# Spreading two thirds of the adaLN modulation matvecs over the input-projection phase

**Profiler page.** How to read it: one execution, slowest core, us unless ns; L and a number is a source line. 1 busy time by engine, 2 the same in 40 slices (tenths; PEclk the granted TensorE clock), 3 DMA queues, 4 the chain that set the end, 5 groups by cost and what they waited for, 6 DMA issues and landing times. The chain is left out here.

```text
span 12039.7 us, 188861 instructions; the slowest of 8 cores (12004.5 to 12039.7 us)
## 1 busy us (share of the span) xinstructions
PE 10218.1 (85%) x70630; PEld 5322.6 (44%) x70630; DVE 2595.3 (22%) x6630; ACT 5434.9 (45%) x6495; POOL 390.4 (3%) x667
## 2 busy tenths in 40 slices
PE   0199998645888888888888888699999999999998
PEld 0144444322555555555555555344444444444443
DVE  0112222274222222222222222201111111111111
ACT  0122223124988888888888888501011111101110
POOL 0011111100000000000000000000000000000000
PEclk9899999856999999999999999899999999999999
DMA  9744455301121212111100000144544444454543
GB/s 130 142 133 128 133 139 151 104 18 50 31 49 31 49 31 49 27 40 22 40 13 21 3 3 3 63 163 150 181 159 169 164 164 163 164 179 150 178 165 142
DMA packets 326745, 1171.90 MB, mean 97 GB/s; under 512 B 31056, under 2 KB 113232, under 8 KB 301600
## 3 DMA queue, kind: packets, MB, share of 16 engines
q1 hardware_dynamic: 273888, 907.62, 22.8%
q0 software_dynamic: 51968, 252.21, 10.5%
HBM read 1201.21 MB, written 201.80 MB: 117 GB/s over the span
## 5 line engine op out<-in xcount | busy, mean ns | idle before, releaser
L270 ACT ACTIVATE pt<-pbS,bB 128x1024 bf16<-128x1024 f32 x3840 | 3956.8, 1196 | 129.5 <-PE pbS L263 121.3
L260 PE MATMUL pb<-vbt,pt 128*128 128x129 bf16 x32768 | 2792.9, 230 | 174.8 <-DVE accS L274 115.4
L260 PEld LDWEIGHTS pb<-vbt,pt 128*128 128x128 bf16 x32768 | 1995.7, 101 | 1242.6 <-issue 1242.6
L263 PE MATMUL pbS<-qbt,kbt 64*128 64x512 bf16 x8192 | 1704.7, 400 | 413.0 <-ACT pt L268 132.1
L263 PE MATMUL pbS<-h,w 128*128 128x512 bf16 x8960 | 1961.6, 379 | 16.6 <-ACT h L270 16.6
L263 PEld LDWEIGHTS pbS<-h,w 128*128 128x128 bf16 x8960 | 877.0, 98 | 1075.2 <-issue 19.3
L263 PE MATMUL pbS<-ffT,wd 128*128 128x512 bf16 x4576 | 1004.3, 379 | 1.0 <-DVE ffT L278 1.0
L263 PEld LDWEIGHTS pbS<-qbt,kbt 64*128 64x128 bf16 x8192 | 507.4, 93 | 1031.7 <-issue 961.0
L268 ACT ACTIVATE sg<-pbS 128x512 f32<-128x512 f32 x280 | 167.2, 597 | 1701.4 <-PE pbS L263 1701.3
L268 ACT ACTIVATE sqs<-xt 128x512 bf16<-128x512 f32 x256 | 161.2, 630 | 1572.7 <-DVE xt L274 1572.7
L263 PEld LDWEIGHTS pbS<-ffT,wd 128*128 128x128 bf16 x4576 | 447.7, 98 | 541.1 <-issue 1.5
(11 more groups left out here) (109 smaller groups left out, 6013.3 us busy)
## 6 DMA issues: line engine op xcount, KB each, us to landing
w<-w_gate_bf SPq DMA_DIRECT2D x352, 512.0 KB, 3.2
w<-w_up_bf SPq DMA_DIRECT2D x352, 512.0 KB, 3.2
wd<-w_down_bf SPq DMA_DIRECT2D x128, 1408.0 KB, 6.0
wb<-w_in_bf SPq DMA_DIRECT2D x138, 512.0 KB, 4.2
xs<-xT SPq DMA_DIRECT2D x32, 2048.0 KB, 16.4
w<-w_o_bf SPq DMA_DIRECT2D x128, 512.0 KB, 4.0
wa<-w_ada POOLq DMA_DIRECT2D x96, 512.0 KB, 8.3
wv<-w_in_bf SPq DMA_DIRECT2D x16, 2048.0 KB, 19.1
```

The costliest lines, as they stand in the source:

```text
L260: fn = lambda e, o=out, l=lhsT, r=rhs, a=start, b=stop: e.matmul(o, lhsT=l, rhs=r, start=a, stop=b, skip_group_check=True)
L263: fn = lambda e, o=out, l=lhsT, r=rhs, a=start, b=stop: e.matmul(o, lhsT=l, rhs=r, start=a, stop=b)
L270: fn = lambda e, o=out, i=in_, f=func, s=scale, b=bias: e.activation(out=o, in_=i, func=f, bias=b, scale=s)
```

**Timings so far.**

- time, median of 2 runs: 12113.52 us (12032.0 to 12195.04)
- the profiled execution's own time: 12041.47 us
- its span, slowest core: 12039.7 us
- PE busy: 10218.1 us (85%)
- DVE busy / ACT busy / POOL busy: 2595.3 (22%) / 5434.9 (45%) / 390.4 us (3%)
- idle time of PE before the `wa` matmuls: 432.7 us
- 200 to 300 us: PE busy, granted clock, DMA share: 18.12 us, 1.00, 1.04
- 486 to 600 us: the same: 17.01 us, 0.71, 0.39
- 900 to 1200 us: the same: 281.82 us, 0.96, 0.46
- 900 to 1200 us: DVE, ACT, POOL busy: 64.41, 82.11, 45.85 us

**Reference program.**

```python
mod = jnp.einsum('bd,de->be', jax.nn.silu(c), w_ada[l]) + b_ada[l]
sh1, sc1, g1, sh2, sc2, g2 = jnp.split(mod[:, None, :], N_MOD, axis=-1)
h = rms_norm(x, norm1_gain[l]) * (1.0 + sc1) + sh1
proj = jnp.einsum('bsd,de->bse', h, w_in[l])
...
out_a = rms_norm(windowed_gqa(qa, ka, va, a_sink[l], slopes_a), a_out_gain[l])
...
od = diff_attention(qd, kd, vd, lam, slopes_b)
out_b = (rms_norm(od, diff_subln_gain[l]) * (1.0 - lam_init)).reshape(b_, s_, B_WIDTH)
mix = jnp.einsum('bse,ed->bsd', jnp.concatenate([out_a, out_b], axis=-1), w_o[l])
x = x + g1 * mix
h2 = rms_norm(x, norm2_gain[l]) * (1.0 + sc2) + sh2
ff = jax.nn.silu(jnp.einsum('bsd,df->bsf', h2, w_gate[l])) * jnp.einsum('bsd,df->bsf', h2, w_up[l])
x = x + g2 * jnp.einsum('bsf,fd->bsd', ff, w_down[l])
return rms_norm(x, final_gain)
```

**Change tried.** The first phase computes 32 of the 96 chunks (`sh1` and `sc1`). The other 64 are put in a list; in the projection one is taken from it after each item, and one last entry adds the bias and forms `G2`. A chunk's DMA and its matmuls are recorded together. The first phase's tiles stay allocated through the projection, there is no barrier between the two phases, and the projection uses six banks, as `pb0` holds the matvec's sums.

```diff
--- before.py
+++ after.py
@@ -287,7 +287,9 @@
             act(out, in_, AF.Ln, reads=list(reads) + ["epsb"], writes=writes, bias=epsb[:, 0:1], scale=scale)
             act(out, out, AF.Exp, reads=writes, writes=writes, scale=-0.5)
 
-        with contextlib.ExitStack() as st:
+        st0 = contextlib.ExitStack()
+        st = st0
+        if True:
             c_f = sbt(st, "c_f", [128, KC], F32)
             c_bf = sbt(st, "c_bf", [128, KC], BF16)
             bada = sbt(st, "bada", [128, 96], F32)
@@ -321,16 +323,25 @@
             S.op("dve", lambda e: e.memset(epsb[:], EPS), writes=["epsb"])
             act(c_bf[:], c_f[:], AF.Silu, reads=["c_f"], writes=["c_bf"])
             pm = banks[0]
-            for ec in range(96 if "B" not in SKIP else 0):
+
+            def ada_chunk(ec):
                 w = wa[ec % 3]
                 wk = "wa%d" % (ec % 3)
                 dma("pool", w[:], w_ada[ec], writes=[wk])
                 for kc in range(KC):
                     mm(pm[:, ec:ec + 1], w[:, kc, :], c_bf[:, kc:kc + 1], kc == 0, kc == KC - 1,
                        reads=[wk, "c_bf"], writes=["pb0"])
-            tt("dve", mod[:], pm[:, 0:96], bada[:], ALU.add, reads=["pb0", "bada"], writes=["mod"])
+
+            for ec in range(32):
+                ada_chunk(ec)
+            tt("dve", mod[:, 0:32], pm[:, 0:32], bada[:, 0:32], ALU.add, reads=["pb0", "bada"], writes=["mod"])
             stt("dve", G1[:], mod[:, 16:32], 1.0, n1[:], ALU.add, ALU.mult, reads=["mod", "n1"], writes=["G1"])
-            stt("dve", G2[:], mod[:, 64:80], 1.0, n2[:], ALU.add, ALU.mult, reads=["mod", "n2"], writes=["G2"])
+            ada_q = [(lambda ec=ec: ada_chunk(ec)) for ec in range(32, 96)]
+
+            def ada_fin():
+                tt("dve", mod[:, 32:96], pm[:, 32:96], bada[:, 32:96], ALU.add, reads=["pb0", "bada"], writes=["mod"])
+                stt("dve", G2[:], mod[:, 64:80], 1.0, n2[:], ALU.add, ALU.mult, reads=["mod", "n2"], writes=["G2"])
+            ada_q.append(ada_fin)
             tt("dve", lp[:, 0, :], lq[:, 0, :], lq[:, 1, :], ALU.mult, reads=["lq"], writes=["lp"])
             tt("dve", lp[:, 1, :], lq[:, 2, :], lq[:, 3, :], ALU.mult, reads=["lq"], writes=["lp"])
             S.op("dve", lambda e: e.reduce_sum(out=ls[:], in_=lp[:], axis=AX.X), reads=["lp"], writes=["ls"])
@@ -348,7 +359,12 @@
                 dma("sp", dbg[:, 112:128], G2[:], reads=["G2"])
                 dma("sp", dbg[:, 129:137], esink[:], reads=["esink"])
                 dma("sp", dbg[:, 137:139], ls[:], reads=["ls"])
-            S.emit()
+            p1_on = stop_after >= 1 and "1" not in os.environ.get("KNOPH", "")
+            if not p1_on:
+                while ada_q:
+                    ada_q.pop(0)()
+                S.emit()
+                st0.close()
 
         if stop_after >= 1 and "1" not in os.environ.get("KNOPH", ""):
             with contextlib.ExitStack() as st:
@@ -374,7 +390,7 @@
                     xk, qk, rk = "xs%d" % i, "sq%d" % i, "rs%d" % i
                     dma("sp", x_[:], xT[:, :, t0:t0 + 256], writes=[xk])
                     act(q_[:], x_[:], AF.Square, reads=[xk], writes=[qk])
-                    bk, bkey = nextbank()
+                    bk, bkey = nextbank(6, 1)
                     for kc in range(KC):
                         mm(bk[:, 0:256], ones[:], q_[:, kc, :], kc == 0, kc == KC - 1, reads=[qk, "ones"], writes=[bkey])
                     rstd_ops(r_[:], bk[:, 0:256], 1.0 / D, reads=[bkey], writes=[rk])
@@ -398,7 +414,7 @@
                     cnt["w"] += 1
                     w, wk = wb[i], "wb%d" % i
                     dma("sp", w[:], w_in_bf[cc], reads=["cw_in%d" % (cc // 4)], writes=[wk])
-                    bl = [nextbank() for _ in tgs]
+                    bl = [nextbank(6, 1) for _ in tgs]
                     for kc in range(KC):
                         for j, tg in enumerate(tgs):
                             mm(bl[j][0][:, :], w[:, kc, :], hT[hb][:, kc, tg * 512:(tg + 1) * 512], kc == 0, kc == KC - 1,
@@ -461,10 +477,15 @@
                         if e8 + 1 < 8 and nxt < 4 and wi % 2 == 1:
                             subgroup(e8 + 1, nxt)
                             nxt += 1
+                        if ada_q:
+                            ada_q.pop(0)()
                     while e8 + 1 < 8 and nxt < 4:
                         subgroup(e8 + 1, nxt)
                         nxt += 1
+                while ada_q:
+                    ada_q.pop(0)()
                 S.emit()
+            st0.close()
 
         if stop_after >= 2:
             with contextlib.ExitStack() as st:
```

**Effect.** The edit cost 4.2% of the run time.

The time after stands to the time before as 1.0422, 95% interval 1.0392 to 1.0452: the change makes the kernel 4.2% slower. The profiled execution took 12536.08 us (span 12534.5 us) against 12041.47 us before (12039.7 us).

The account below looks back on a forecast made before the run. The prediction took DMA as the first bound (TensorE waiting for adaLN weights), then TensorE's in-order stream in the projection. 700 us cost minus 250 us saved, 450 us slower from runs near 12040 us, gave 12480 us, range 12300 to 12700.

Parts of the forecast that it names:

- Nothing is prefetched, in spite of three buffers: In the projection, each deferred load is issued only after the item's stores, so TensorE stands still about 9 us a chunk.
- The way out that the forecast named for the other side: In the projection, weight loads leave before the item's end: 64 us cost against 250 saved, kernel about 11900 us.
- The clock after the pauses: In the projection, TensorE's clock is low after each wait, so 32 matmuls take 8.92 instead of 7.07 us, 1.9 us more.
- The small matmuls: In the projection, each deferred chunk's 16 small matmuls take 1 us of TensorE.
- What the normalisation blocks give back: In the projection, a normalisation block in eleven of the gaps, and vanishing waits for squares, give back about 70 us.
- The gain of the head: Before the projection, 64 chunks removed save 200 us and 50 of the head's 112 us go, together 250 us.
- The sum: Whole kernel: 700 us cost in the projection minus 250 us saved ahead of it, 450 us slower.
- The base: Whole kernel: the 450 us are counted from runs near 12040 us, giving 12480 us, range 12300 to 12700.

**Why the direction was right, and which figures were off.**

**The main cause.** The kernel is 4.2% slower because each of the 64 deferred weight chunks is loaded at the place where it is used. GpSimd issues the load behind the stores of the item (mostly 32 matmuls of 512 columns) that TensorE has just ended, and TensorE's next instruction needs it. TensorE waited 572 us for these loads in the projection, and its clock fell in the pauses, which cost another 111 to 124 us; the projection took 720.6 us longer, against 217 us won ahead of it. With the same loads at the same places and only the matmuls moved one item later, the kernel took 11968 us instead of some 12540 us, and two items later 11933 us, where the kernel before took 12038 and 12051 us.

**Nothing is prefetched, in spite of three buffers: right.** The forecast was a standstill of about 9 us a chunk, from the evacuation, the issue of two stores and of the load, and a landing in 5.9 to 8.3 us. Measured were 8.9 us in the mean (572.4 / 64), with loads landing in 6.6 us in the median. The way out that the forecast named for the other side, a load that leaves before the item's end, did not occur: all 64 chunks made TensorE wait.

**The clock after the pauses: right in size.** Forecast were 1.9 us a chunk. TensorE's busy time in the projection rose by 147 us, of which the small matmuls are 23 to 36 us: 1.7 to 1.9 us a chunk are left for the clock. In one item after an 8 us pause the granted clock was 0.52 for the first 4.5 us and 1.00 after them. The rows below show that item by its two halves, and then the next item's matmuls: at first they start 0.43 us apart, later 0.22 us.

```profile
608.00:612.50 4.50, 4.50 (x22) 1.72 (x20) 0.00 (x0) 0.00 (x0) 0.00 (x0) 0.52 0.00 0
612.50:617.00 4.50, 4.50 (x23) 1.96 (x20) 0.00 (x0) 0.00 (x0) 0.00 (x0) 1.00 0.00 0
```

```profile
628.13 0.63 PE L263 MATMUL pb<-hT,wb 128*128 128x512 bf16 x1
628.56 0.63 PE L263 MATMUL pbS<-hT,wb 128*128 128x512 bf16 x1
...
630.29 0.38 PE L263 MATMUL pbS<-hT,wb 128*128 128x512 bf16 x1
630.51 0.38 PE L263 MATMUL pb<-hT,wb 128*128 128x512 bf16 x1
```

These are 1.2 and 2.4 GHz: the Trainium skill (TensorE: Matmul & The Clock Gate, Wait — 56ns, not 53.3ns?) gives 426.7 and 215.7 ns between the starts of two such matmuls at the two levels, and the trace agrees (427 and 216 ns in the mean over the two parts of the item that these lines are from).

**The small matmuls: over-sized.** The forecast had 1 us for each chunk's 16 matmuls. They are busy for 0.56 us, and with the deferred loads left out and only these matmuls kept, the projection was 33 us longer than with neither, 0.5 us a chunk.

**What the normalisation blocks give back: wrong.** The forecast let the normalisation blocks (the squares, sums and scaling of the next 256 tokens) in eleven of the gaps, and waits for squares that vanish, give back about 70 us. The gaps with a block are indeed short (eleven waits of 0.2 to 3.3 us), some 80 us less than eleven ordinary waits of 8.7 us. But fourteen other waits are 13 to 18 us long, some 92 us more than ordinary ones. In each of the fourteen SyncE had just issued a large load of the projection (2 MB of `xs`, or 1 to 4 MB of `wv`), and the chunk's load took 11.8 us in the mean from its issue to its use, where 6.3 us are ordinary. Six were also issued late, 3.6 to 6.2 us after the item's end instead of 2.3. Five of these items follow a block and are evacuated late, as ScalarE first does the block's 16 activations. One of them in the timeline; the item's last matmul had ended at 433.7 us:

```profile
434.58 0.55 SPq L255 DMA_DIRECT2D xs<-xT  x1
...
437.29 0.54 POOL L255 DMA_DIRECT2D wa<-w_ada  x1
...
448.09 0.56 PE L263 MATMUL pbS<-c_bf,wa 128*128 128x1 bf16 x16 [14.36 <-DMA wa<-w_ada]
```

With each deferred load cut to a sixteenth, fourteen waits of 10 to 16 us were left, again each with such a large load issued just before. That the large load is what holds the chunk's load up is argued from this, as no run moved it. The waits for squares did not vanish either: 125.3 us in the body, against 125.6 us before.

**The gain of the head: over-sized.** Forecast were 200 + 50 = 250 us, measured 217 us. The 64 chunks left the first phase as said (188 us). But the projection's head, 112 us from the last matvec to the first projection matmuls, fell only to 82 us. The wait for the first load of `xs` and its squares fell from 36.3 to 7.0 us, while the chain of four normalisation blocks, of which only two have buffers ahead, stayed as it was: waits of 15.8 us three times, and 12.5 us at the end.

**The sum: 45 us short.** Forecast were 450 us more, measured 495 us on the profiled executions. The projection took 720.6 us longer, 11.3 us a chunk, where 12 us a chunk (768 us) were forecast before anything was given back. That is 47 us less, but the blocks' 70 us did not come, the head gave 33 us less, and the rest of the kernel was 8 us shorter.

**The base: the step that failed.** The stated 12480 us, with a range of 12300 to 12700 us, is this sum counted from runs near 12040 us. Over all runs the kernel before has a median of 12661 us, 621 us above that base, and the kernel after one of 13290 us, 590 us above the top of the range. The four executions of the change at the clock of the profiled one took 12525 to 12555 us, inside the range. A range for a median of all runs would have had to allow for the base itself moving by 5%, of which two runs 1.35% apart (12032 and 12195 us) gave only a hint. The median lies 5 to 6% above the fastest execution for both kernels, so this says nothing of the change; what makes it so, no run here shows.

**What to carry to other kernels.**

Work that is moved into a busy phase must bring its loads in ahead of the matmuls by more than the chain from issue to landing; recording load and use together in an in-order stream gives no prefetch, however many buffers there are. Count the chain with all that the issuing queue has before it, here the evacuation and the stores of the item just ended. A pause can cost TensorE more than its length, since the clock is low afterwards: here 1.5 us on top of 4.7 us, but nothing on top of 0.65 or 1.32 us. And look at what else is on the way: fourteen loads behind one of 1 to 4 MB made TensorE wait 13 to 18 us instead of 8.7 us.

**What the runs showed of the hardware that was not expected.**

- With each deferred load cut to a sixteenth, a pause of 4.66 us on TensorE was already enough for the next 32 matmuls to take 8.53 instead of 7.07 us, while with the matmuls one item later waits of 0.65 and 1.32 us left them at 7.07 us. In the projection a wait of 4.7 us thus costs 1.5 us more than its length.
- With the 64 loads kept and their matmuls left out, 64 MB of extra reads cost the projection only 37 us, while its DMA share rose from 0.48 to 0.59.
- The other way round contention was dear: a deferred load cut to 64 KB and issued just behind one of 1 to 4 MB took 8.2 us in the mean from its issue to its use, against 2.8 us without one ahead.
